# A float32 mixture-of-experts trunk layer: the spare weight tile takes a second tile, early refills are cut in pieces, and the second product's bias moves to the second couple's scatter

**Profiler page.** The page is one execution under the profiler, slowest core; times in us unless marked ns, Lnnn a source line. Parts: engine busy times, 40 slices in busy tenths (PEclk is TensorE's granted clock), DMA queues, the critical chain, the costliest instruction groups (busy, mean ns, idle before and its releaser), DMA issues.

```text
span 1245.5 us, 14387 instructions
## 1 busy us (share of the span) xinstructions
PE 1134.8 (91%) x5725; PEld 588.2 (47%) x5725; DVE 395.9 (32%) x834; ACT 194.2 (16%) x417; POOL 15.9 (1%) x29
## 2 busy tenths in 40 slices
PE   7999999999998998989897989898898989897996
PEld 4877899888433342434242433334343334242432
DVE  6486783534522130303030303213030303030433
ACT  3125323003111010101020101101010101020102
POOL 0020000000000000000000000000000000000000
PEclk9989999999998999999999999999999999999998
DMA  9895653785989999999999999999999999999994
GB/s 360 316 326 193 221 169 102 270 326 214 370 363 431 416 433 431 430 430 431 433 430 431 430 430 432 431 431 430 429 432 432 430 432 429 430 431 430 423 425 161
DMA packets 69912, 467.01 MB, mean 375 GB/s; under 512 B 8404, under 2 KB 33288, under 8 KB 43896
## 3 DMA queue, kind: packets, MB, share of 16 engines
q1 hardware_dynamic: 67232, 460.11, 89.4%
q0 software_dynamic: 1616, 6.23, 1.4%
q10 hardware_dynamic: 1032, 0.23, 0.1%
HBM read 463.93 MB, written 2.62 MB: 375 GB/s over the span
## 4 chain that ended last, share of the span: by engine, by line
PE 70%; DMA 27%; DVE 1%; issue 1%; SPq 1%; ACT 1%; DVEq 0%; ACTq 0%
DMA raw_ring<-in_w_mlp_dram 26%; PE ps L1868 21%; PE ps L1890 16%; PE ps L1592 8%; PE ps L1850 5%; PE ps L1844 3%; PE ps L1900 2%; PE ps L1737 2%; PE ps L1603 2%; PE ps L1747 2%; PE ps L1690 1%; PE ps L1588 1%; DMA raw_ring<-in_w_ada_dram 1%; PE ps L1532 1%; PE ps L1527 1%
## 5 line engine op out<-in xcount | busy, mean ns | idle before, releaser
L1868 PE MATMUL ps<-raw_b,xs 128*64 128x512 f32 x992 | 343.8, 624 | 57.4 <-DMA raw_ring<-in_w_mlp_dram 29.0
L1868 PE MATMUL ps<-raw_ring,xs 128*64 128x512 f32 x1040 | 356.1, 619 | 24.1 <-DMA raw_ring<-in_w_mlp_dram 23.0
L1868 PEld LDWEIGHTS ps<-raw_b,xs 128*64 128x64 f32 x992 | 110.7, 143 | 278.4 <-issue 238.7
L1370 DVE COPY hs_lin<-ps 128x512 f32<-128x512 f32 x16 | 11.1, 691 | 541.6 <-PE ps L1868 541.6
L1868 PEld LDWEIGHTS ps<-raw_ring,xs 128*64 128x64 f32 x1040 | 115.2, 142 | 107.9 <-issue 107.8
L1890 PE MATMUL ps<-raw_b,act 128*64 128x512 f32 x528 | 120.7, 595 | 0.7 <-DMA raw_ring<-in_w_mlp_dram 0.7
L1890 PE MATMUL ps<-raw_ring,act 128*64 128x512 f32 x496 | 113.6, 595 | 0.0
L1592 PE MATMUL ps<-hT,raw_ring 128*128 128x256 f32 x480 | 105.5, 380 | 0.0
L1592 PEld LDWEIGHTS ps<-hT,raw_ring 128*128 128x128 f32 x480 | 90.7, 190 | 13.2 <-issue 1.3
L815 ACT ACTIVATE h<-ps 128x512 f32<-128x512 f32 x16 | 9.6, 597 | 489.1 <-PE ps L1868 489.1
L1890 PEld LDWEIGHTS ps<-raw_b,act 128*64 128x64 f32 x528 | 37.4, 137 | 71.7 <-issue 70.0
(11 more groups left out here) (313 smaller groups left out, 885.2 us busy)
## 6 DMA issues: line engine op xcount, KB each, us to landing
raw_b<-in_w_mlp_dram SPq DMA_DIRECT2D x90, 2048.0 KB, 16.6
raw_ring<-in_w_mlp_dram SPq DMA_DIRECT2D x89, 2048.0 KB, 16.9
raw_ring<-in_w_ada_dram SPq DMA_DIRECT2D x24, 1024.0 KB, 8.9
raw_ring<-in_w_in_dram SPq DMA_DIRECT2D x20, 1024.0 KB, 7.8
raw_ring<-in_w_mlp_dram SPq DMA_DIRECT2D x14, 1024.0 KB, 12.2
raw_b<-in_w_mlp_dram SPq DMA_DIRECT2D x8, 1024.0 KB, 15.2
raw_ring<-in_w_out_dram SPq DMA_DIRECT2D x4, 1024.0 KB, 8.4
raw_ring<-in_w_proj_a_dram SPq DMA_DIRECT2D x2, 1024.0 KB, 10.7
```

What stands on the lines that cost most here:

```text
L1868: last = mm(ps[64 * ab:64 * ab + 64, nb, :], xs[:, 2 * i + j, SLOTS * ab:SLOTS * ab + SLOTS], expert_slot(slot_of(g, i, ab))[:, 2 * FF * j ...
```

**Old kernel.**

- median of 3 runs: 1245.4 us (1243.31 to 1251.05)
- the profiled execution, its own time: 1247.31 us
- its span: 1245.5 us
- PE (TensorE) busy: 1134.8 us, 91%
- DVE, ACT busy: 395.9 us (32%), 194.2 us (16%)
- HBM read: 463.93 MB, mean 375 GB/s
- chain that ended last: PE 70%, DMA 27%
- one DVE step on 128x512 of `lin` or `act` (product steps): 692 ns
- the clip of `lin`, 128x512: 426 ns
- bias added from `ps`, 128x256, to `glu` or `lin`: 419 and 415 ns
- the sigmoid on ACT, 128x512: 647 ns
- a tile of 2 MB from issue to landing, several in flight: 16.6 to 16.9 us

**Reference program.**

```python
def moe_block(h, w_router, b_router, w1, b1, w2, b2):
    logits = h @ w_router + b_router
    top_val, top_idx = lax.top_k(logits, 4)
    gates = softmax(top_val)
    ...
    # each expert e, over the tokens that chose it:
    hm = xb @ w1[e] + b1[e]                       # (n, 1024) @ (1024, 2048)
    glu = minimum(hm[:, :1024], 7.0)
    lin = clip(hm[:, 1024:], -7.0, 7.0)
    act = glu * sigmoid(1.702 * glu) * (lin + 1.0)
    y_e = act @ w2[e] + b2[e]                     # (n, 1024) @ (1024, 1024)
    ...
    y = sum over the four experts of gate * y_e
```

**Patch.** Tile number n counts the 2 MB tiles in order of use, 12 to a couple. Tile 6 lies in `extra_tile` before and after; with the change tile 14 (of the second couple) lies there too, and the tiles behind it are one slot of the ring further. Tile 12 is issued after the third weight step instead of the fourth, and tile 14 after the fourth instead of the fifth. Tiles 7 to 10 are brought in pieces, whose first ones are issued inside the first and second weight steps. In the first couple the scatter is gone, and the gather of the second couple's tokens stands behind the first step of the second product, in two other banks. The bias of the second product is held in `norm_w` and is multiplied in the second couple's scatter, four more products that add to the same banks; the final norm's weights are loaded into `norm_w` after that. All counts of scatters fall by four.

```diff
@@ -186,6 +186,8 @@
...
         picked_first = pick_g
+        b2_rows = norm_w[0:NE, :]
+        st_first = onw[:, 0:T]
         hs_glu = h[:, 0, :]
@@ -306,7 +308,6 @@
...
                      [(PAIRS - 1, 3, 1), (PAIRS - 2, 4, 1), (PAIRS - 2, 5, 1), (PAIRS - 1, 4, 1), (PAIRS - 1, 5, 1), (PAIRS - 1, 5, 2)]}
-        first_full = [sem(f"first_full{n}") for n in range(2)]
         first_rows = sem("first_rows")
@@ -394,9 +395,16 @@
...
             n = 2 * p + ab
-            if isinstance(base, int) and base == 0 and n <= EXPERT_RING:
-                return n, 1
-            return (n - EXPERT_RING - 1) % EXPERT_RING, base * 2 + (2 + (n - EXPERT_RING - 1) // EXPERT_RING)
+            if isinstance(base, int) and base * 2 * TILES + n <= HELD:
+                n += base * 2 * TILES
+                if n < RING_TILES:
+                    return n, 1
+                if n == HELD:
+                    return EXTRA, 2
+                s = (n - RING_TILES) % EXPERT_RING
+                return s, 2 + (n - RING_TILES) // EXPERT_RING + MORE_PIECES[s]
+            s = (n - RING_TILES - 1) % EXPERT_RING
+            return s, base * 2 + (2 + (n - RING_TILES - 1) // EXPERT_RING + MORE_PIECES[s])

@@ -406,10 +414,10 @@
...
             engine.wait_ge(expert_full[slot], count * 16)
-            if isinstance(g, int) and (g, q, ab) in FIRST_CUT:
-                engine.wait_ge(first_full[FIRST_CUT.index((g, q, ab))], 16)
-
-        FIRST_CUT = ((0, 3, 1), (0, 4, 0))
+
+        RING_TILES = EXPERT_RING + 1
+        HELD = 2 * RING_TILES
+        MORE_PIECES = (2, 2, 1, 1, 0, 0)

@@ -464,12 +472,17 @@
...

-            def pair_tiles(g, e_a, e_b):
-                for q in range(TILES):
+            def pair_tiles(g, e_a, e_b, first=0, last=TILES):
+                for q in range(first, last):

...
                     expert_tile(e_b, q, 1, g)
+
+            def tile_piece(q, ab, cols):
+                s = slot_of(0, q, ab)
+                src = w1_v[:, ab, q, cols] if q < W1_TILES else w2_v[:, ab, q - W1_TILES, cols]
+                sp.dma_start(expert_slot(s)[:, cols], src).then_inc(expert_full[s], 16)

@@ -482,24 +495,33 @@
...
                 expert_tile(s % 2, s // 2, s % 2)
-            for piece in range(2):
-                if piece == 0:
-                    sp.wait_ge(first_rows, 1)
-                else:
-                    sp.wait_ge(tile_used, 1)
-                cols = slice(2048 * piece, 2048 * piece + 2048)
-                for n, (g, q, ab) in enumerate(FIRST_CUT):
-                    s = slot_of(g, q, ab)
-                    src = w1_v[:, ab, q, cols] if q < W1_TILES else w2_v[:, ab, q - W1_TILES, cols]
-                    sp.dma_start(expert_slot(s)[:, cols], src).then_inc(expert_full[s] if piece == 0 else first_full[n], 16)
+            sp.wait_ge(first_rows, 1)
+            tile_piece(3, 1, slice(0, 1024))
+            tile_piece(4, 0, slice(0, 1024))
+            sp.wait_ge(first_rows, 2)
+            tile_piece(3, 1, slice(1024, 2048))
+            tile_piece(4, 0, slice(1024, 2048))
+            sp.wait_ge(tile_used, 1)
+            tile_piece(3, 1, slice(2048, 4096))
+            tile_piece(4, 0, slice(2048, 4096))
+            sp.wait_ge(first_rows, 3)
+            tile_piece(4, 1, slice(0, 2048))
+            tile_piece(5, 0, slice(0, 2048))
             sp.wait_ge(tile_used, 2)
-            expert_tile(1, 4, 1)
-            expert_tile(0, 5, 0)
+            tile_piece(4, 1, slice(2048, 4096))
+            tile_piece(5, 0, slice(2048, 4096))
             sp.wait_ge(tile_used, 3)
             expert_tile(1, 5, 1)
+            expert_tile(2, 0, 0, 1)
+            sp.wait_ge(tile_used, 4)
+            expert_tile(3, 0, 1, 1)
+            expert_tile(2, 1, 0, 1)
+            sp.wait_ge(tile_used, 5)
+            expert_tile(3, 1, 1, 1)
             with sp.Fori(1, PREV) as i:
-                pair_tiles(i, i * 2, i * 2 + 1)
-            for p, (g, q) in enumerate(END):
+                pair_tiles(i, i * 2, i * 2 + 1, 2)
+                pair_tiles(i + 1, i * 2 + 2, i * 2 + 3, 0, 2)
+            for p, (g, q) in enumerate(END[2:], 2):

@@ -555,11 +577,7 @@
...
             assert len(small_loads) == N_SMALL
-            pool.dma_start(norm_w[:, :], final_norm_w.rearrange("(a n) -> a n", a=1).broadcast_to([P, D])).then_inc(ld_fin, 16)
-            for n in range(2):
-                nc.gpsimd.memset(ysb[:, 512 * n:512 * n + 512], 0.0).then_inc(ysb_ready, 1)
-            pool.wait_ge(ysb_ready, 2)
-            pool.dma_start(ysb[0:NE, :], b_mlp2[0]).then_inc(ld_b2, 16)
+            pool.dma_start(norm_w[0:NE, :], b_mlp2[0]).then_inc(ld_b2, 16)

@@ -587,6 +605,8 @@
...
             nc.gpsimd.memset(yacc, 0.0).then_inc(y_start, 1)
+            pool.wait_ge(sc_mm, 4)
+            pool.dma_start(norm_w[:, :], final_norm_w.rearrange("(a n) -> a n", a=1).broadcast_to([P, D])).then_inc(ld_fin, 16)

@@ -798,18 +818,18 @@
...

-            def xs_scale(bank):
+            def xs_scale(bank, at=4):

                 for k in range(4 * bank, 4 * bank + 4):
-                    last = nc.scalar.activation(xs[:, k, :], ps[:, 4 + bank, P * (k % 4):P * (k % 4) + P], ACT.Identity,
+                    last = nc.scalar.activation(xs[:, k, :], ps[:, at + bank, P * (k % 4):P * (k % 4) + P], ACT.Identity,
                                                 scale=ffn_col[:, 32 + k:33 + k], bias=ffn_col[:, 24 + k:25 + k])
...

-            def st_copy(n, bank=0):
+            def st_copy(n, bank=0, to=st):
                 a.wait_ge(st_mm, n + 1)
-                nc.scalar.activation(st[:, :], ps[:, bank, 0:T], ACT.Copy).then_inc(st_ready, 1)
-
-            def hidden(g, w1_end, gather_next=True):
+                nc.scalar.activation(to[:, 0:T], ps[:, bank, 0:T], ACT.Copy).then_inc(st_ready, 1)
+
+            def hidden(g, w1_end, gather_next=True, first=False):

@@ -819,14 +839,18 @@
...
                     nc.scalar.activation(sig[:, cs, :], glu[:, cs, :], ACT.Sigmoid, scale=ALPHA).then_inc(sig_ready, 1)
-                    if hf == 0 and gather_next:
+                    if hf == 0 and gather_next and not first:
                         a.wait_ge(gather_mm, g + 2)
...
                         xs_scale(1)
-
-            def body(g):
-
-                hidden(g, g * TILES + W1_TILES)
+                if first:
+                    a.wait_ge(gather_mm, g + 2)
+                    xs_scale(0, 2)
+                    xs_scale(1, 2)
+
+            def body(g, first=False):
+
+                hidden(g, g * TILES + W1_TILES, first=first)
                 st_copy(g + 1)
@@ -836,9 +860,9 @@
...
                 expert_exp(tt)
-            st_copy(0, 6)
+            st_copy(0, 6, st_first)
             a.wait_ge(parts_ready, 2)
-            body(0)
+            body(0, True)
             with a.Fori(1, PREV) as i:
@@ -1311,7 +1335,7 @@
...

-                v.wait_ge(sc_mm, g * 4 + (n + 1))
+                v.wait_ge(sc_mm, g * 4 + (n - 3))
                 into = x_sb if isinstance(g, int) and g == LAST else yacc
@@ -1377,14 +1401,15 @@
...
                         hidden_out(hf)
-                    for n in range(4):
-                        add_y(g, n)
+                    if not (isinstance(g, int) and g == 0):
+                        for n in range(4):
+                            add_y(g, n)
                 elif order == "add first":
...
                         add_y(g, n)
-                    v.wait_ge(y_added, g * 4 + 4)
+                    v.wait_ge(y_added, g * 4)
                     for tt in range(TT):
...
@@ -1835,20 +1860,23 @@
...

-            def gather(n):
+            def gather(n, bank=4):

...
                         for part in range(3):
-                            last = mm(ps[:, 4 + k // 4, P * (k % 4):P * (k % 4) + P], h_parts[:, tt, part, d_cols(k)], pick[:, tt, :],
+                            last = mm(ps[:, bank + k // 4, P * (k % 4):P * (k % 4) + P], h_parts[:, tt, part, d_cols(k)], pick[:, tt, :],
                                       start=(tt == 0 and part == 0), stop=(tt == 1 and part == 2))
...

-            def into_tokens(n):
-
-                mm(ps[:, Y_BANKS[n], :], st[:, P * (n // 2):P * (n // 2) + P], ysb[:, 512 * (n % 2):512 * (n % 2) + 512],
-                   start=True, stop=True).then_inc(sc_mm, 1)
+            def into_tokens(n, bias=False):
+
+                rows, cols = slice(P * (n // 2), P * (n // 2) + P), slice(512 * (n % 2), 512 * (n % 2) + 512)
+                last = mm(ps[:, Y_BANKS[n], :], st[:, rows], ysb[:, cols], start=True, stop=not bias)
+                if bias:
+                    last = mm(ps[:, Y_BANKS[n], :], st_first[0:NE, rows], b2_rows[:, cols], start=False, stop=True)
+                last.then_inc(sc_mm, 1)

@@ -1870,7 +1898,7 @@
...
                         last.then_inc(half_mm, 1)
-                    if isinstance(g, int) and (g, i, n) == (0, 0, 3):
+                    if isinstance(g, int) and (g, i, n) in ((0, 0, 1), (0, 0, 3), (0, 1, 3)):
```

(54 more changed lines are left out.)

**Estimate beforehand.** Behind the first couple the weight stream at 430 GB/s was taken as the bound; -3.1 (main hole) -1.1 (small hole) +1.2 (norm weights) = -3.0 us gave 1242.4 us, range 1238 to 1247, within 1% at 0.95.

**Outcome.** About level: a run takes 0.26% less time than it did.

| | before | with the change |
|---|---|---|
| median | 1246.1 us (20 runs, 1242.57 to 1251.05) | 1243.54 us (20 runs, 1239.5 to 1245.55) |
| span of the profiled execution | 1245.5 us | 1237.7 us |
| end of the first weight step, us of the span | 315.9 | 313.8 |

The ratio is 0.9974, 95% interval 0.9964 to 0.9984: 2.0 to 4.5 us less. The two profiled spans lie 7.8 us apart, more than the medians.

What follows compares the result with a forecast made beforehand.

Steps and rivals of the forecast that it cites:

- The main hole: First couple, 350 to 355 us, 4.2 us lost: a hole remains, only earlier in tile order; the stream gains 3.1 us.
- The first down step: First couple: waits for act, starts at 342.2 us instead of 345.8 and ends at 349.2.
- the second down step's head start: First couple: the second down step ends about 359.5 us, before 360.1; tiles 16 and 17 wait for it.
- The pieces: Early refills in the first couple: their head start is lost in the remaining hole, so they bring nothing.
- The small hole in the second couple: Stream at 400 to 420 us, 407 for 430 GB/s: should close, 1.1 us of gain.
- the four bias products: Second couple's scatter: 3.6 us as before, falling where PE has waiting time, so no cost in the sum.
- The norm weights: Final norm's weights, 0.5 MB, now load inside the full stream: 1.2 us of cost.

**Why the prediction was right, and which of its terms were not.**

**The cause.** From the second couple on the kernel is bound by its stream of expert weights at 430 GB/s, with TensorE waiting for tiles, and no bytes were saved. What moved its end is idle time of that stream in the first couples (holes: stretches in which it carries less than its full rate). Read from the two traces, from 10 us before the first weight step's end to 110 us behind it, the stream lost 13.9 us before and 10.3 us after; 1.2 us of new traffic (0.5 MB of norm weights) go against that, and the stream ended 2.5 us earlier in the trace. The median fell from 1246.1 to 1243.54 us, the ratio is 0.9974 (0.9964 to 0.9984); that all of this is the stream is not shown, see what stays open. That such a hole is paid for in full was shown by issuing one more tile a step earlier: the hole of 3.3 us closed, the stream ended 3.0 us earlier still, and the ratio to the kernel before went to 0.9951 (0.9935 to 0.9966).

**The forecast of 1242.4 us, in 1238 to 1247, within 1%**: measured 1243.54 us. It was 3.0 us taken off a median of 1245.4 us, from 3 runs; over 20 runs the kernel before took 1246.1 us, which is 0.7 of the 1.1 us between forecast and result.

**The main hole (forecast 3.1 us of gain): right in mechanism and order, somewhat larger.** The forecast said that a hole remains, only earlier in the order of tiles, since tiles 16 and 17 wait for the second down step. It does: 144 GB/s from 355 to 360 us, where 350 to 355 had been 66 GB/s. Up to 60 us behind the first weight step the stream lost 13.0 us before and 9.3 after, a gain of 3.7 us. The first down step was forecast to start 26.3 us after the first weight step; it started 25.8 us after it, behind a wait of 2.04 us for the activations. The term that was too small is the second down step's head start: it was forecast to end 43.6 us after the first weight step (44.2 before), and ended after 42.9.

**The pieces (forecast: nothing): held by the trace.** The forecast said that the head start of the refills cut in pieces is lost in the hole that remains. They start the refill earlier, and 1.2 us less are lost ahead of the first step's end. With the old pieces put back the hole ahead of tile 16 was 1.5 us instead of 3.3, and the stream ended at the same point within 0.2 us. By times alone this isn't settled: 0.9987 (0.9971 to 1.0003) with the old pieces.

**The small hole in the second couple (forecast: closes, 1.1 us of gain): failed.** The stream lost 0.9 us there before and 1.0 after. The step that failed is that the four bias products "fall where PE has waiting time" (PE is TensorE). They stand behind the wait for the last tile of the first product and ahead of the first down step, whose end lets the next refill go, so there they can delay the stream and fill no idle time. They were also mis-sized: four products over 32 rows, among four over 128, made the scatter 8.3 us long instead of 3.6, so they cost 4.7 us and not the 3.6 of the old bias scatter. In the kernel with the new order of TensorE's work alone (scatter, gather and bias moved, no second tile in the spare buffer) the second couple ate the whole gain: 2.3 us less were lost in the first couple and 2.3 us more in the second (184 GB/s for five microseconds), and its ratio was 1.0000 (0.9990 to 1.0010). With the spare tile alone, and so without these products, nothing was lost there. With both, the stream is far enough ahead that only 1.0 us is lost. Without the bias products and with the norm weights loaded early the ratio was 0.9948 (0.9935 to 0.9961), about 3 us under the full change.

**The norm weights (forecast 1.2 us of cost): as forecast in bytes**, 389.5 MB for 389.0 from 10 us before the first weight step's end on. That they cost 1.2 us of time is not shown: they moved between 401.0 and 411.0 us, and part of that is the hole of the second couple, which they may have filled.

So two errors offset each other: 0.6 us too little for the first hole, 1.1 us too much for the second. The sum was 3.0 us; the stream's end shows 2.5, the medians 2.6. That the sum came out this near is in part luck.

**What each half is worth.** The second tile in the spare buffer alone moved the stream's end by 3.1 us, more than the full change did (2.5), and its time was 0.9987 (0.9976 to 0.9997); the new order alone moved it by 1.0 us the wrong way. Both fill the same hole, so their gains don't add up, and only the second brings the bias products and the norm load into the stream.

**What stays open.** The time of a kernel also holds the stages ahead (the first weight step ended anywhere from 313.8 to 319.1 us in these traces) and the tail behind the stream. The tail's last products ran at a granted clock of 0.75 before and 1.00 after:

```profile
1233.00:1237.00 4.00, 3.29 (x6) 1.01 (x4) 1.93 (x4) 1.84 (x5) 0.00 (x0) 0.75 0.00 0
```

```profile
1226.00:1230.00 4.00, 2.92 (x7) 0.95 (x5) 3.07 (x5) 2.49 (x7) 0.00 (x0) 1.00 0.00 0
```

The first of these lines is the kernel before, the second the one with the change. From the last scatter but one to the end of the span the kernel before took 34.9 us, the new order alone 34.3 and a first try of the spare tile, which read three tiles from the wrong buffers, 37.7; there the last scatter ran at granted clocks of 0.75 and below. The five others took 32.2 to 32.6 us, with the clock at 1.00. The three slow tails belong to the kernel before and to the two with ratios of 1.0000 and above: the first try's was 1.0007 (0.9995 to 1.0019), though its stream ended 3.3 us earlier than before. So a rival stands beside the stream for a part of the 2.6 us, a tail that is shorter with the change. It can't be the whole: the full change and the one with one more tile a step earlier both have the short tail (32.4 and 32.2 us), and their times still lie 2.9 us apart, as their streams do (3.0). Nor can all 2.5 us of the tail lie in the medians beside the 3.2 us gained between the first weight step's end and the last scatter but one, since together they are more than the 4.5 us at the interval's end. Whether the tail is chance of a run or belongs to a kernel was not tried; with one trace of each kernel it stays open.

**What to carry to other kernels.**

In a kernel that is bound by a stream, ask of every refill what the queue waits for, and look for the stretches in which the stream stands still: an early refill is worth only the part that the next hole does not take back, and a hole that is closed, with none opening behind it, is worth its full length. Work that is moved "to where the engine waits anyway" is free only if it stands ahead of the wait in the engine's order; behind the wait and ahead of the step that frees a buffer it delays the stream. Two measures against the same hole don't add up, so price each of them alone.

**What the runs showed of the hardware.**

Products over 32 rows that alternate with products over 128 rows into the same banks took longer than the products over 128 rows alone: each product, two records of the trace, takes 1.05 us of TensorE's time (16 records in 8.3 us), where in the plain scatter it takes 0.90 (8 records in 3.6 us), at a granted clock of 1.00 in both. The Trainium skill (page "TensorEngine Tiling (Array Packing)", Key Properties) says that changing the tiling mode drains the engine. The rows agree with such a cost, 0.15 us for each change by the difference; no run here took the alternation away alone.

The granted clock after a wait for a tile is not the same from run to run. The same weight step, after waits of 3.2 to 3.6 us for its tile, took 7.1 us with the full change (clock 1.00), 8.8 with the spare tile alone (0.69 from 385 to 390) and 9.9 without the bias products (0.58 from 380 to 385) as well as in the kernel before (0.51 from 385 to 390). The Trainium skill (page "TensorE: Matmul & The Clock Gate", Part 1: The HAM clock gate) has two levels, 1.2 and 2.4 GHz; the shares between 0.5 and 1.00 are stretches that hold both. This shifts the next refill by up to 2.8 us. What it does to the hole of the second couple is not separated here: the stream lost 1.0 us there with the step of 7.1 us, nothing with 8.8, and 0.9 with each of the two of 9.9.

After a buffer came free the stream was not back at its rate at once: the second down step ended at 356.7 us, the traffic showed from 357.5 to 358.0 at 98 GB/s and reached 393 GB/s only from 359.5 on.

```profile
357.50:358.00 0.50, 0.50 (x6) 0.21 (x4) 0.00 (x0) 0.00 (x0) 0.00 (x0) 1.00 0.39 98
358.00:358.50 0.50, 0.50 (x6) 0.16 (x4) 0.00 (x0) 0.00 (x0) 0.00 (x0) 1.00 2.02 360
358.50:359.00 0.50, 0.50 (x4) 0.14 (x2) 0.00 (x0) 0.00 (x0) 0.00 (x0) 1.00 0.37 98
359.00:359.50 0.50, 0.50 (x4) 0.14 (x2) 0.00 (x0) 0.00 (x0) 0.00 (x0) 1.00 0.57 164
359.50:360.00 0.50, 0.50 (x4) 0.14 (x2) 0.00 (x0) 0.00 (x0) 0.00 (x0) 1.00 0.92 393
```

So when the queue had run dry, it took 2.8 us from the step's end until the stream was back, in which some 2.0 us' worth of bytes went missing (an estimate from these windows at 430 GB/s). With one more tile queued ahead no such stretch is seen: 419 and 436 GB/s from 355 to 365 us.
